# An eight-slot weight ring: one DMA for each unit, or one for each half of its columns

**Profiler page.** The page is one execution under the profiler, slowest core; times in us unless marked ns, Lnnn a source line. Parts: engine busy times, 40 slices in busy tenths (PEclk is TensorE's granted clock), DMA queues, the critical chain, the costliest instruction groups (busy, mean ns, idle before and its releaser), DMA issues.

```text
span 979.2 us, 8798 instructions; the slowest of 8 cores (967.5 to 979.2 us)
## 1 busy us (share of the span) xinstructions
PE 761.1 (78%) x3226; PEld 547.7 (56%) x3226; DVE 776.0 (79%) x847; ACT 469.3 (48%) x538; POOL 72.4 (7%) x51
## 2 busy tenths in 40 slices
PE   5177877888778797887979589788888788777776
PEld 2055655566656597765756455555555555445544
DVE  0898989977677676776889999788888778877886
ACT  4211212672020232332369467666666666666664
POOL 0750001000000027100001200000000000000000
PEclk9579999989999998998889889999999999999999
DMA  9949999999999999999998999999999999999992
GB/s 278 345 149 322 328 334 327 346 339 342 329 345 341 332 334 340 342 337 343 313 294 287 339 339 341 325 345 343 340 335 342 342 336 338 339 341 333 342 330 102
DMA packets 44602, 315.74 MB, mean 322 GB/s; under 512 B 4912, under 2 KB 5184, under 8 KB 6800
## 3 DMA queue, kind: packets, MB, share of 16 engines
q1 hardware_dynamic: 43776, 312.18, 94.8%
q0 software_dynamic: 784, 3.01, 0.9%
HBM read 314.65 MB, written 0.52 MB: 322 GB/s over the span
## 4 chain that ended last, share of the span: by engine, by line
DMA 48%; PE 28%; DVE 16%; ACT 4%; issue 3%; SPq 1%; POOL 1%; DVEq 0%; ACTq 0%; POOLq 0%
DMA raw<-in_w_gu 18%; DMA raw<-in_w_in 17%; DMA raw<-in_w_down 10%; DVE w_lo L877 7%; PE PS L367 4%; DVE raw L884 4%; ACT w_hi L659 3%; PE PS L368 3%; DMA raw<-in_w_ada 2%; PE PS L430 2%; PE PS L383 2%; PE PS L431 2%; PE PS L432 2%; PE PS L392 1%; PE PS L394 1%
## 5 line engine op out<-in xcount | busy, mean ns | idle before, releaser
L659 ACT ACTIVATE w_hi<-raw 128x1024 fp32r<-128x1024 f32 x391 | 395.6, 1051 | 403.0 <-DMA raw<-in_w_in 271.4
L877 DVE TENSOR_TENSOR w_lo<-raw,w_hi 128x1024 fp32r<-128x1024 f32 x391 | 467.8, 1234 | 124.3 <-ACT w_hi L659 122.6
L884 DVE CUSTOM_DVE_ANT_0 raw<-raw,cs 128x2048 f32<-128x2048 f32 x96 | 225.0, 2355 | 23.5 <-DMA raw<-in_w_ada 22.9
L367 PE MATMUL PS<-w_hi,h 128*128 128x512 f32 x352 | 158.0, 449 | 57.1 <-DVE w_lo L877 56.4
L368 PE MATMUL PS<-w_lo,h 128*128 128x512 f32 x352 | 141.6, 402 | 0.0
L367 PEld LDWEIGHTS PS<-w_hi,h 128*128 128x128 f32 x352 | 67.5, 192 | 123.7 <-DVE w_lo L877 86.6
L367 PE MATMUL PS<-w_hi,f_parts 128*128 128x512 f32 x176 | 78.4, 446 | 30.1 <-DVE w_lo L877 29.7
L392 PE MATMUL PS<-Hs,w_hi 128*128 128x512 f32 x128 | 56.0, 438 | 49.0 <-DVE w_lo L877 48.9
L368 PEld LDWEIGHTS PS<-w_lo,h 128*128 128x128 f32 x352 | 68.2, 194 | 8.9
L430 PE MATMUL PS<-w_hi,Hs 128*128 128x512 f32 x128 | 53.2, 416 | 24.7 <-DVE w_lo L877 24.7
L368 PE MATMUL PS<-w_lo,f_parts 128*128 128x512 f32 x176 | 70.3, 399 | 0.0
(11 more groups left out here) (167 smaller groups left out, 908.6 us busy)
## 6 DMA issues: line engine op xcount, KB each, us to landing
raw<-in_w_ada SPq DMA_DIRECT2D x96, 1024.0 KB, 17.6
raw<-in_w_gu SPq DMA_DIRECT2D x88, 1024.0 KB, 19.9
raw<-in_w_in SPq DMA_DIRECT2D x48, 1024.0 KB, 16.8
raw<-in_w_down SPq DMA_DIRECT2D x42, 1024.0 KB, 20.2
raw<-in_w_out SPq DMA_DIRECT2D x16, 1024.0 KB, 7.9
xh<-in_x SPq DMA_DIRECT2D x4, 1024.0 KB, 12.4
late<-in_bias_da POOLq DMA_DIRECT2D x1, 2048.0 KB, 24.2
raw<-in_w_down SPq DMA_DIRECT2D x3, 512.0 KB, 17.8
```

The costliest lines, as they stand in the source:

```text
L367: pe.matmul(bank(b), stationary(k), hi, start=k == 0, stop=False)
L659: act.activation(w_hi[:, hi_half(n)], raw[:, raw_half(n)], ACT.Copy).then_inc(hi_made, 1)
L877: dve.tensor_tensor(w_lo[:, raw_half(n)], raw[:, raw_half(n)], w_hi[:, hi_half(n)].bitcast(F32), ALU.subtract)\
L884: dve.tensor_tensor_reduce(raw[:, a:a + UNIT], raw[:, a:a + UNIT], cs[:, :], 1.0, 0.0, ALU.mult, ALU.add, modp[:, b:b + 1]).then_inc(ada_d ...
```

**Timings so far.**

| | before |
|---|---|
| time, median of 3 runs | 979.95 us (978.31 to 980.16) |
| span of the profiled execution, slowest core | 979.2 us |
| spans of the 8 cores | 967.5 to 979.2 us |
| busy: TensorE / VectorE / ScalarE | 761.1 / 776.0 / 469.3 us |
| DMA over the span | 315.74 MB, mean 322 GB/s, 44602 packets |
| load queue (q1), share of 16 engines | 94.8% |
| chain that ended last, by engine | DMA 48%, TensorE 28%, VectorE 16%, ScalarE 4% |

**Task.**

```python
mod = silu(c) @ w_ada + b_ada                     # 2048 -> 6 * 2048: shifts, scales, gates
sh1, sc1, g1, sh2, sc2, g2 = jnp.split(mod, 6, axis=-1)
h = rms_norm(x, norm1_g) * (1 + sc1) + sh1
proj = h @ w_in                                   # q, k, v of two head groups
...                                               # neighbourhood and differential attention
mix = jnp.concatenate([na_o, da_o], axis=-1) @ w_out
x = x + g1 * mix
h2 = rms_norm(x, norm2_g) * (1 + sc2) + sh2
ff = (silu(h2 @ w_gate) * (h2 @ w_up)) @ w_down   # 2048 -> 5632 -> 2048
x = x + g2 * ff
return rms_norm(x, final_g)
```

**Modification.** The semaphore of a slot becomes two, one for each half of the columns. `load` issues two DMAs for a unit, each of 128 partitions x 1024 float32. `split_hi` waits for the semaphore of its half, `dot` for both. The last two units are loaded as before.

```diff
-        raw_in = [sem(f"raw_in{i}") for i in range(RING)]
+        half_in = [[sem(f"half_in{i}_{w}") for w in range(2)] for i in range(RING)]
...
-        def landed(eng, pos):
-            eng.wait_ge(raw_in[pos % RING], 16 * (pos // RING + 1))
+        def landed(eng, pos, w):
+            eng.wait_ge(half_in[pos % RING][w], 16 * (pos // RING + 1))
...
-                sp.dma_start(raw[:, slot_of(pos):slot_of(pos) + UNIT], src).then_inc(raw_in[pos % RING], 16)
+                for w in range(2):
+                    a = slot_of(pos) + w * HALF
+                    sp.dma_start(raw[:, a:a + HALF], src[:, w * HALF:(w + 1) * HALF]).then_inc(half_in[pos % RING][w], 16)
...
                 if n < H_END - 4:
-                    landed(act, W_POS[n // 2])
+                    landed(act, W_POS[n // 2], n % 2)
...
             def dot(i):
 
-                landed(dve, ADA_POS[i])
+                for w in range(2):
+                    landed(dve, ADA_POS[i], w)
```

**Predicted.** The prediction took the kernel to be bound by its weight stream where the change acts. It summed 980 - 0 (earlier first halves) + 1 us (second waits) to 981 us, 8 times in 10 between 974 and 992 us.

**Effect.** Change in run time: +4.2%.

The changed kernel took 1019.55 us (median of 4 runs, 1013.25 to 1021.79); the kernel before, run beside it, 979.13 us (975.25 to 980.16). The ratio is 1.0423, with a 95% interval of 1.0388 to 1.0458: 40 us slower.

What follows compares the result with a forecast made beforehand.

Steps and rivals of the forecast that it cites:

- The kernel is bound by its weight stream: From 810 to 940 us: DMA engines busy for a share of 1.00, moving 338 GB/s, six of eight slots queued.
- an earlier landing of a first half: ScalarE's split of a first half could start some 1.5 us earlier; worth nothing at share 1.00, 0 in the sum.
- where it was lower: Shares 0.46 (50 to 75 us) and 0.91 (480 to 540 us): no gain, as VectorE is busy and its work stays.
- Twice the issues cost nothing: 290 more issues of 0.33 us on a queue engine that mostly waits for slots; nothing added to the sum.
- The second wait before each dot product: On VectorE, before each of 96 dot products: unpriced by any row, taken as 1 us in all.
- Pieces of 4 KB and 2 KB rows at the end of the stream: Last two units, cores 3 and 4: 331 and 347 GB/s for a full share, so smaller rows keep the stream's rate.
- The strongest way to slower: All smaller rows at core 3's 331 GB/s, 2% under 338, over some 825 us of full share: +17 us, 997 us.

**Why the prediction was wrong.**

The main cause of the 40 us is where the halves lie in HBM. A half of a unit's columns is 128 pieces of 4 KB that stand 8 KB apart. With the same two DMAs, the same 4 KB rows and the same waits, but each half stored as one block of 512 KB, the kernel took 994.61 us instead of 1019.55: 25 of the 40 us, and 1.6% over the kernel before in place of 4.2%. The other way round, one DMA for each unit and 4 KB rows as a load of every other 4 KB took 1092.91 us, where the same rows one behind the other took 993.89 (the order of `w_ada` was changed along with the addresses). The rest is about what smaller rows cost by themselves: one DMA for each unit with 4 KB rows behind one another took 1.5% more than the kernel before, some 15 us (9 to 20).

TensorE's granted clock was lower too, 0.89 as the mean of the cores where before it was 0.92. That does not explain the time: from 100 to 150 us the DMA engines stayed busy, at a mean share of 0.97 (0.99 before), while they moved 301 GB/s in place of 334.

Point by point:

- *The kernel is bound by its weight stream, and an earlier landing of a first half is worth nothing where the DMA share is 1.00.* Right. The share stayed at 1.00 from 850 to 980 us, and where it was lower, 0.51 from 50 to 75 us, VectorE was again busy for 24.9 of 25 us, as the prediction had it. ScalarE waited for the loads of `w_gu` 79.5 us in 135 waits, where before it was 73.3 us in 72. Two half loads from contiguous blocks, which land halves as early, ended where one load with 4 KB rows did (994.61 and 993.89 us).
- *Twice the issues cost nothing, at 0.33 us each.* The size was wrong: an issue took 1.07 us in the median. The consequence held: with the halves in blocks an issue took 1.11 us, and the kernel was 25 us faster than the changed one. Why an issue took longer was not shown. The second wait before each dot product, put at 1 us in all, was not measured by itself.
- *Pieces of 4 KB and 2 KB rows at the end of the stream moved 331 and 347 GB/s for a full share, on both sides of 338, so the stream keeps its rate.* This is the step that failed: the loss of rate was put at nothing, and it measured 40 us, some 25 for the addresses and some 15 for the rows. The two figures came from a stretch in which the loads run out, at shares of 0.36 and 0.17. Since a share is given to two digits, 0.36 stands for anything from 326 to 335 GB/s and 0.17 for 337 to 358, so they could not have settled a loss of 2%. In the changed kernel the same stretch of the same cores gave 361 and 398 GB/s for a full share, while the full stream moved 301 GB/s from 100 to 150 us and 333 from 700 to 800 us (means over the cores; 334 and 339 before). The last pieces of the kernel before even had the harmful addresses, every other 4 KB, and did not show it. Rows of such a stretch cannot price a full stream.
- *The strongest way to slower: all smaller rows run 2% below the old rate, +17 us, 997 us in all.* That was the smaller part of what happened: 333 against 339 GB/s late in the kernel, and some 15 us with smaller rows alone. The prediction kept it outside its range of 974 to 992 us, and it left out the addresses altogether: the diff shows `src[:, w * HALF:(w + 1) * HALF]`, a read with gaps, where `src` was one block.

A smaller row has a cost of its own, some 6 to 8 ns for each added row on a DMA engine: rows of 4 KB added some 15 us for 8 more rows for each unit and engine, rows of 2 KB some 50 us for 24 more, with 290 units. The Trainium skill's page "DMA: Bandwidth & Descriptors" says in its section "Why small descriptors are slow (HBM only)" that the DMA engine's internal bus has a fixed overhead for each packet. The runs agree that a row has a cost beside its bytes, and show it at 4 KB, where it takes 1.5% of this kernel; that it arises on that bus no run here shows.

Three things stay open. What in the HBM path minds the gaps was not shown. Nor was why they cost little once the feed-forward's first matrix is being loaded: one DMA with every other 4 KB moved 267 GB/s from 100 to 150 us and 331 from 700 to 800 us. And of the number of DMAs it is only known that it is the small part: 290 more DMAs of 16 rows of 16 bytes cost some 9 us (6 to 12), two real DMAs in place of one 0.7 us, which is within the uncertainty and includes whatever the earlier use of a half gave back. On the gaps, the Trainium skill's page "DMA: Bandwidth & Descriptors" has in its section "Latency and other measured facts" a slow case of copies whose rows stand a large power of two apart, 512 KiB or more, with the advice to lay tiles out contiguously; aliasing of HBM channels is named there as an inference. The runs here show a loss at a pitch of 8 KB, and that contiguous blocks took most of it away.

**What to carry to other kernels.**

When a load that fills the DMA engines is split, read the two new access patterns as HBM sees them: split it so that each part stays one block (by the layout of the weights, where that is free), and keep rows long. Where the DMA engines were already busy all the time, finer landing bought nothing here. Price a new row size or pattern from a stretch in which the stream runs at full share, never from its last loads.

**What was not expected of the hardware.**

A busy share of 1.00 does not mean a constant rate: the same share from 700 to 800 us stood for 339, 334 and 319 GB/s with rows of 8, 4 and 2 KB (means over the cores).

With each unit loaded by two DMAs, onto partitions 0 to 63 and 64 to 127, in whole rows of 8 KB, the slowest core moved 228 GB/s from 100 to 150 us at a share of 1.02, where one DMA onto 128 partitions moved 331 there; the kernel took 1300 us. The Trainium skill's page "SBUF — State Buffer", section "Door 1: The DMA port swizzle (why `[64,N]` ≈ `[32,N]`)", has DMA bandwidth depend on how many of 16 ports the partitions reach, with bit 6 of the partition number choosing one of a pair; partitions 0 to 63 then reach 8 of them, and 64 to 127 the other 8. The loss agrees in direction. But it is no fixed price: from 800 to 900 us cores 4 and 7 moved 347 and 341 GB/s with the same DMAs, while cores 5 and 6 moved 226 and 225. What decides between the two was not shown, and no run here tried another choice of 64 partitions.
